# Expert bias rows copied to eight partitions, and one bias matmul per PSUM bank instead of two

**Profiler page.** One profiled execution on the slowest core, in us unless ns is written; L12 is line 12 of the kernel. 1 busy time (PEld: TensorE's weight loads), 2 busy tenths in 40 slices (PEclk: granted clock), 3 DMA queues, 4 the chain that ended last, 5 costly groups with the idle time before them and its releaser, 6 DMA issues.

```text
span 1356.0 us, 15201 instructions
## 1 busy us (share of the span) xinstructions
PE 1237.8 (91%) x6512; PEld 652.4 (48%) x6512; DVE 383.5 (28%) x672; ACT 256.3 (19%) x385; POOL 9.1 (1%) x7
## 2 busy tenths in 40 slices
PE   5989999999989999999988988988899898889986
PEld 4879886999973343334323322422333242233321
DVE  4277775665241121112111111121111111111111
ACT  3556652343220010001000000100100010000001
POOL 0020000000000000000000000000000000000000
PEclk9999999999999999999998999999999999998998
DMA  9433441497739999999999999999999999999995
GB/s 277 140 117 94 125 125 32 134 356 232 268 128 365 417 418 417 416 416 418 417 418 418 417 417 416 416 418 418 418 418 418 417 416 416 417 418 417 418 418 220
DMA packets 121537, 456.31 MB, mean 337 GB/s; under 512 B 9562, under 2 KB 54651, under 8 KB 88381
## 3 DMA queue, kind: packets, MB, share of 16 engines
q1 hardware_dynamic: 119996, 454.58, 85.3%
q10 hardware_dynamic: 1472, 0.74, 0.2%
HBM read 454.24 MB, written 1.05 MB: 336 GB/s over the span
## 4 chain that ended last, share of the span: by engine, by line
PE 57%; DMA 35%; SPq 4%; DVE 2%; ACT 1%; issue 1%; ACTq 0%; DVEq 0%
DMA ring<-in_w_gate_up 34%; PE bank L878 16%; PE total L639 8%; PE bank L893 8%; PE bank L639 7%; PE bank L650 3%; SPq L538 3%; PE bank L844 3%; PE bank L866 1%; PE bank L658 1%; PE total L658 1%; PE bank L852 1%; DMA ring<-in_dft_table 1%; PE total L904 1%; PE bank L884 1%
## 5 line engine op out<-in xcount | busy, mean ns | idle before, releaser
L878 PE MATMUL bank<-ring,hy_area 128*64 128x512 f32 x2048 | 465.2, 598 | 46.3 <-DMA ring<-in_w_gate_up 46.3
L878 PEld LDWEIGHTS bank<-ring,hy_area 128*64 128x64 f32 x2048 | 135.9, 136 | 351.6 <-issue 216.3
L893 PE MATMUL bank<-ring,xn_area 128*64 128x512 f32 x1024 | 237.0, 617 | 21.6 <-ACT xn_area L1212 21.6
L893 PEld LDWEIGHTS bank<-ring,xn_area 128*64 128x64 f32 x1024 | 73.1, 142 | 165.9 <-issue 135.7
L1585 DVE TENSOR_SCALAR qk_area<-bank 128x512 f32<-128x512 f32 x32 | 22.1, 692 | 453.0 <-PE bank L878 453.0
L1208 ACT ACTIVATE qk_area<-qk_area 128x512 f32<-128x512 f32 x32 | 20.2, 631 | 520.7 <-DVE qk_area L1585 520.7
L1601 DVE SCALAR_TENSOR_TENSOR xn_area_r<-bank,tmp_area,xn_area_r 128x512 fp32r<-128x512 f32 x32 | 24.0, 751 | 315.7 <-ACT xn_area_r L1217 315.7
L1296 DVE TENSOR_TENSOR front_r<-ring,slot_r 128x1024 fp32r<-128x1024 f32 x72 | 87.9, 1223 | 70.9 <-ACT slot_r L1061 70.9
L1061 ACT CAST slot_r<-ring 128x1024 fp32r<-128x1024 f32 x72 | 74.8, 1041 | 22.8 <-PE total L639 22.6
L1217 ACT ACTIVATE xn_area_r<-bank,tmp_area 128x512 fp32r<-128x512 f32 x32 | 22.0, 687 | 240.2 <-PE bank L893 240.2
L866 PE MATMUL bank<-tmp_area_r 128*128 128x512 f32 x128 | 41.5, 449 | 8.0 <-DVE qk_area L1586 5.3
(11 more groups left out here) (281 smaller groups left out, 1100.3 us busy)
## 6 DMA issues: line engine op xcount, KB each, us to landing
ring<-in_w_gate_up SPq DMA_DIRECT2D x256, 1024.0 KB, 21.0
ring<-in_w_down SPq DMA_DIRECT2D x128, 1024.0 KB, 24.7
ring<-in_w_in SPq DMA_DIRECT2D x32, 1024.0 KB, 5.8
ring<-in_w_branch_gla SPq DMA_DIRECT2D x4, 1024.0 KB, 6.1
ring<-in_w_branch_hy SPq DMA_DIRECT2D x4, 1024.0 KB, 6.5
ring<-in_w_out SPq DMA_DIRECT2D x4, 1024.0 KB, 5.3
x<-in_x SPq DMA_DIRECT2D x2, 512.0 KB, 4.3
gla_area<-in_hy_decay SPq DMA_DIRECT2D x1, 1024.0 KB, 11.2
```

The lines of the kernel that those rows point to most:

```text
L878: last = pe.matmul(banks[bk][half * CAP:(half + 1) * CAP, :], xeT[:, j, q, :], slot(where(j))[:, c:c + 512], start=False, stop=(j == GU_CH ...
L893: last = pe.matmul(banks[2][half * CAP:(half + 1) * CAP, :], half_of(actT, f), slot(where(j))[:, c * D + half * 512:c * D + (half + 1) * 512],
```

**Timings so far.**

- time, median of 3 runs: 1358.02 us (1357.86 to 1365.55)
- profiled execution, its own time: 1358.02 us
- its span in the profile: 1356.0 us
- TensorE matmul busy: 1237.8 us (91%)
- VectorE busy: 383.5 us (28%)
- ScalarE busy: 256.3 us (19%)
- DMA queue of the stream, share of 16 engines: 85.3%
- granted TensorE clock, mean: 0.979

**Reference program.**

```python
for e in range(N_EXPERTS):
    gu = ht @ w_gate_up[e] + b_gate_up[e]
    gate, up = gu[:, :D_FF], gu[:, D_FF:]
    gate = jnp.minimum(gate, SWIGLU_LIMIT)
    up = jnp.clip(up, -SWIGLU_LIMIT, SWIGLU_LIMIT)
    act = gate * jax.nn.sigmoid(SWIGLU_ALPHA * gate) * (up + 1.0)
    out = out + combine[:, e:e + 1] * (act @ w_down[e] + b_down[e])
```

**Change tried.** The two parts of an expert's bias, four rows each, are copied from SBUF to SBUF by two small DMAs of 8 KB into eight neighbouring partitions (`b_rows`, two buffers, at partitions 0 and 64). SyncE issues them on the queue that carries the weights: experts 0 and 1 ahead of the ring's steady loop, every later expert right behind the issue of its first weight chunk. The two selectors are now 8 x 256, hold a one for the high row and a one for the remainder row, and are written once. `bias(e)` waits for the copies of its expert instead of its selector, and makes one matmul of 8 rows for each bank. VectorE writes no selector in the expert loop.

```diff
-        b_pick = [tmp_r[:, 768 + 256 * k:1024 + 256 * k] for k in range(2)]
+        b_rows = [tmp_r[64 * k:64 * k + 8, 768:1280] for k in range(2)]
+        b_pick = [tmp_r[64 * k:64 * k + 8, 1280:1536] for k in range(2)]
...
+            sp.wait_ge(bias_ready, 1)
+
+            def rows(e):
+                for m, part in enumerate(b_parts):
+                    sp.dma_start(b_rows[e % 2][4 * m:4 * m + 4, :].bitcast(F32), part[4 * e:4 * e + 4, :].bitcast(F32)).then_inc(b_rows_loaded[e % 2], 16)
+
+            rows(0)
+            rows(1)
             sp.wait_ge(xe_psum, 1)
...
             for n in range(SLOTS, E * CH):
                 sp.wait_ge(chunks_used, n - SLOTS + 1)
                 moe(n)
+                if n % CH == 0:
+                    rows(n // CH)
...
             def bias(e):
 
-                pe.wait_ge(pick_ready, e + 1)
+                pe.wait_ge(b_rows_loaded[e % 2], 32 * (e // 2 + 1))
                 for bk in range(2):
-                    for m, part in enumerate(b_parts):
-                        pe.matmul(banks[bk][:, :], b_pick[e % 2][:, bk * P:(bk + 1) * P], part, start=(m == 0), stop=(m == 1))
+                    pe.matmul(banks[bk][:, :], b_pick[e % 2][:, bk * P:(bk + 1) * P], b_rows[e % 2], start=True, stop=True)
...
-            pe.wait_ge(bias_ready, 1)
+            pe.wait_ge(pick_ready, 1)
             bias(0)
...
-            def pick(e):
-
-                nc.vector.tensor_copy(b_pick[e % 2].rearrange("p (c s) -> p c s", c=4),
-                                      ident[:, 4 * e:4 * e + 4].rearrange("p (c o) -> p c o", o=1).to_broadcast([P, 4, CAP])).then_inc(pick_ready, 1)
-
-            pick(0)
-            pick(1)
+            for k in range(2):
+                rows = slice(64 * k, 64 * k + 8)
+                for c in range(4):
+                    one = [ident[rows, 64 * k + 4 * m + c:64 * k + 4 * m + c + 1].to_broadcast([8, CAP]) for m in range(2)]
+                    last = nc.vector.tensor_tensor(b_pick[k][:, c * CAP:(c + 1) * CAP], *one, ALU.add)
+            last.then_inc(pick_ready, 1)
...
-                if e < E - 2:
-                    pick(e + 2)
```

More of the change, by code:

```diff
@@ L441, in build @@
         pick_ready = sem("pick_ready")
+        b_rows_loaded = [sem(f"b_rows_loaded{k}") for k in range(2)]
         one_hot_ready = sem("one_hot_ready")
```

**Effect.** Run time went up by 0.87%.

The changed kernel takes 1370.72 us (median of 9 runs, 1368.83 to 1375.34) against 1358.18 us of the kernel before (9 runs beside it, 1354.73 to 1365.55). The ratio is 1.0087 with a 95% interval of 1.0065 to 1.0107, so it is slower by 9 to 15 us. The profiled execution has a span of 1368.6 us (before 1356.0) and a mean granted TensorE clock of 0.934 (before 0.979).

What follows compares the result with a forecast made beforehand. The prediction took the weight stream to bound the kernel from about 407 us on: 1358.0 - 0.6 (first bias) + 3 (later end) + 3 (copies on the stream) = 1363.4 us, predicted 1363, 8 times in 10 between 1357 and 1374.

Steps and rivals of the forecast that it cites:

- the weight stream sets the time: From about 407 us on, each 1 MB weight chunk takes 2.51 us to arrive, while TensorE needs 1.77 us for it.
- 19 us of saved matmul time: Halving the four bias matmuls saves about 0.6 us per expert, 19 us over 32 experts, mostly turned into waiting for chunks.
- the first expert's 0.6 us: Bias of expert 0, the only share of the saving before the weight stream: a gain of 0.6 us.
- the sum: Whole kernel: 1358.0 us before, minus 0.6 gain, plus 3 at the end, plus 3 for the copies, giving 1363.4 us.
- this lag: At the kernel's end, TensorE having waited in the bias for chunk 372, the last gate_up ends at 1337.0 instead of 1333.3 us.
- the 7.1 of the sum: Down between the last expert's bias and its gate_up, taken as 7.1 us in the reckoning of the late end.
- The two terms: Kernel's end: gate_up ending at 1337.0 instead of 1333.3, last down 7.1 instead of 8.66 us; 2 to 4 remain, say 3.
- the copies' own time: On the weight stream, 60 later copies of 0.5 MB: 1 us over 16 DMA engines, 19 on one, estimated 3.
- the strongest way to end not slower: Copies land ahead of the queued chunks and cost the stream nothing, so only the 0.6 us gain counts: 1357.4 us.

**Why the prediction was right in direction and range, and too small in size.**

Forecast were 1363 us in a range of 1357 to 1374, most likely within 1%; measured were 1370.7 us, 0.87% slower (0.65 to 1.07%), close to the edge of that 1%. So the range held, but the forecast loss was 5 us and the measured one 12.5.

The main cause of the measured outcome is that the small copies share the queue with the weight stream that sets the time, and this costs twice, in parts of similar size. First, the bias matmuls that open each expert wait for copies that are queued behind five weight chunks which TensorE does not need yet, so that TensorE ends behind the stream: issuing the copies twelve chunks earlier cut the loss of the changed kernel from 0.87 to 0.48% (1364.3 us), and a wait for the same weight chunk alone, put into the kernel before, made it slower by 0.47% (0.27 to 0.67%), 6 us. Second, the copies hold up the stream itself: put alone into the kernel before, where no matmul reads them and TensorE waits only for copies of the expert before, they made it slower by 0.28% (0.09 to 0.48%), 4 us, and in all three profiles with copies the stream of weights took 3.5 to 5.5 us longer than in the five without.

Point by point:

- The forecast said that the weight stream sets the time, so that 19 us of saved matmul time gain nothing but the first expert's 0.6 us. Right: the bias fell from 1.2 to 0.7 us, and with neither copies nor wait (and the biases of experts 2 to 31 left out) the kernel was no faster than before (ratios 1.0003 to 1.0034). Even the first expert's half microsecond is lost in the scatter of the start, 404.8 to 408.1 us for one program. One reading behind this was loose: the full 416 to 418 GB/s do not hold in every slice from 407 us on but the last. The slice that starts there has 365; the sum does not use it.
- It said that TensorE must wait in the bias until the expert's first weight chunk has landed, and that the end then comes later. The mechanism was right; its size was not. The last expert's gate_up was to end 3.7 us later by this lag, and the profile shows 5.9. The term assumed the full clock behind the wait. The down of expert 30 took 9.68 us, at a granted clock of 0.73, instead of the 7.1 of the sum: 2.6 us, a little more than the difference. With the wait alone in the kernel before, where that down ran at full clock, the lag was 4.3 us, close to the forecast.
- It took 1.6 us off again, as the last down would take 7.1 instead of 8.66 us. It did in the changed kernel, but that is luck: one program without copies took 7.1 us for it in one profile and 8.6 in another, and with the wait alone it took 8.4. The two terms gave 2.1 us, which the forecast rounded up to 3; measured were 5.9 - 1.5 = 4.4.
- It took 3 us for the copies' own time, between 1 us on all 16 DMA engines and 19 on one. It was 5.0 us in the changed kernel. Each copy ran on four engines; why this makes 5.0 us is not settled.
- Not in the sum: 1.4 us at the start, within the scatter, and 1.8 us at the end, where the output stores took longer to land (median 3.8 us against 2.7). These 1.8 us stand in all four profiles with two bias matmuls for each expert and in none with four; their cause is open.
- As the strongest way to end not slower it named copies that land ahead of the queued chunks. They did not: they took 15.1 us from issue to landing, behind the queue, and TensorE waited 3.1 to 3.2 us for them before each of the last two biases.

**What to carry to other kernels.**

Where a stream sets the time, cutting the work of an engine that waits for it gains nothing, and a small copy on the same queue is not cheap: judge it by the queue's depth at its issue, not by its bytes, and issue it so early that it has landed before its reader comes. Its own time counts too: 60 copies with 0.1% of the bytes made this stream 0.4 to 0.6% longer. And a new wait on an engine at the front of a stream moves that engine's backlog to the end of the kernel, where nothing hides it.

**What the runs showed of the hardware that was not expected.**

- Matmuls that contract over 8 rows instead of 128 in the bias alone, 2 or 4 of some 110 matmuls of an expert, lowered the mean granted clock from 0.98 to 0.95, without any new wait for data (the kernels with them also lack VectorE's selector writes, which was not tested apart). The matmuls went from the full 2.4 GHz level to the 1.2 GHz level in some stretches; the down of one expert then took 8.8 us instead of 7.1. With four such matmuls, where TensorE waits for the weights anyway, this showed in no time (ratio 1.0003). By the Trainium skill, TensorE: Matmul & The Clock Gate, section "Part 1: The HAM clock gate", the clock follows how busy the array has lately been. That the added wait alone lowered it, to 0.949 from 0.982, agrees; the effect of the 8 rows these runs show without an explanation.
- Two small copies of four rows each ran on the same four DMA engines: in all three kernels with copies their single semaphore steps come in four pairs, 0.19 us apart.
- The end of the span was 1.8 us longer in exactly the four profiled executions whose programs do two bias matmuls for each expert: the median landing of the output stores was 3.8 to 3.9 us against 2.7 with four. The trace has a packet of the instruction queue within the last store there; that this is the cause was not tested.
